# Output stage of a two-block model: order of the weight splits, banks of the last tile's transposes, order of its two products

**Trace summary.** One profiled execution on the slowest core, in us unless ns is written; L12 is line 12 of the kernel. 1 busy time (PEld: TensorE's weight loads), 2 busy tenths in 40 slices (PEclk: granted clock), 3 DMA queues, 4 the chain that ended last, 5 costly groups with the idle time before them and its releaser, 6 DMA issues. The chain is left out here.

```text
span 3796.1 us, 42807 instructions
## 1 busy us (share of the span) xinstructions
PE 3522.5 (93%) x17364; PEld 2847.5 (75%) x17364; DVE 1710.9 (45%) x2507; ACT 1103.9 (29%) x1857; POOL 510.8 (13%) x620
## 2 busy tenths in 40 slices
PE   7978789899999997999999989999998899889997
PEld 6864368688888886888888877777676689767786
DVE  3254544444444447444444443232133377633333
ACT  4222432211111114111111133333243466532222
POOL 1705100000000002000000003101101156211212
PEclk9986889899999998999999999999998899999998
DMA  3110032511111123311111124333232453321210
GB/s 85 50 45 0 6 117 90 182 50 50 50 46 44 45 67 118 98 50 51 46 43 45 39 95 156 99 132 108 90 118 76 136 123 92 134 100 55 71 56 23
DMA packets 211612, 292.58 MB, mean 77 GB/s; under 512 B 20824, under 2 KB 151408, under 8 KB 209368
## 3 DMA queue, kind: packets, MB, share of 16 engines
q1 hardware_dynamic: 200088, 253.76, 22.1%
q0 software_dynamic: 8480, 27.43, 1.9%
q10 hardware_dynamic: 2848, 8.64, 0.6%
HBM read 226.20 MB, written 66.25 MB: 77 GB/s over the span
## 5 line engine op out<-in xcount | busy, mean ns | idle before, releaser
L134 PE MATMUL bank<-n_hi,gate_up_lo 128*128 128x512 f32 x1408 | 547.8, 389 | 0.0
L136 PE MATMUL bank<-n_hi,gate_up_hi 128*128 128x512 f32 x1408 | 547.7, 389 | 0.0
L135 PE MATMUL bank<-n_lo,gate_up_hi 128*128 128x512 f32 x1408 | 547.7, 389 | 0.0
L1465 DVE TENSOR_TENSOR ff_acc<-ff_acc,bank 128x1024 f32<-128x1024 f32 x352 | 418.1, 1218 | 27.4 <-PE bank L136 4.6
L1453 DVE TENSOR_TENSOR quarter<-quarter,bank 128x512 f32<-128x512 f32 x88 | 60.5, 688 | 625.2 <-PE bank L136 612.0
L136 PEld LDWEIGHTS bank<-n_hi,gate_up_hi 128*128 128x128 f32 x1408 | 264.3, 188 | 54.9
L134 PEld LDWEIGHTS bank<-n_hi,gate_up_lo 128*128 128x128 f32 x1408 | 264.3, 188 | 54.8
L135 PEld LDWEIGHTS bank<-n_lo,gate_up_hi 128*128 128x128 f32 x1408 | 264.3, 188 | 54.7
L134 PE MATMUL bank<-down_hi,ff_lo 128*128 128x512 f32 x704 | 276.8, 393 | 17.0 <-DVE ff_acc L1465 8.5
L135 PE MATMUL bank<-down_lo,ff_hi 128*128 128x512 f32 x704 | 275.7, 392 | 0.0
L136 PE MATMUL bank<-down_hi,ff_hi 128*128 128x512 f32 x704 | 275.5, 391 | 0.0
(11 more groups left out here) (356 smaller groups left out, 7214.1 us busy)
## 6 DMA issues: line engine op xcount, KB each, us to landing
pw_stage<-in_w_in SPq DMA_DIRECT2D x52, 512.0 KB, 4.6
quarter<-in_w_gate SPq DMA_DIRECT2D x44, 512.0 KB, 4.1
quarter<-in_w_up SPq DMA_DIRECT2D x44, 512.0 KB, 5.4
quarter<-in_w_down SPq DMA_DIRECT2D x44, 512.0 KB
quarter<-h SPq DMA_DIRECT2D x33, 512.0 KB, 3.8
x_ring<-in_x SPq DMA_DIRECT2D x16, 512.0 KB, 3.5
x_res<-in_x SPq DMA_DIRECT2D x16, 512.0 KB, 3.5
h<-x_res ACTq DMA_DIRECT2D x16, 512.0 KB, 2.6
```

Source lines behind the costliest of these rows:

```text
L134: e.matmul(out, lhs[1], rhs[0], start=first, stop=False)
L135: e.matmul(out, lhs[0], rhs[1], start=False, stop=False)
L136: return e.matmul(out, lhs[0], rhs[0], start=False, stop=last)
L1465: e.tensor_tensor(both, both, banks[pair][:, :, :], ALU.add).then_inc(*added.up())
```

**Timings so far.**

| what | value |
| --- | --- |
| times of three executions | 3796.07, 3802.05, 3781.72 us |
| profiled execution, its time and its span | 3797.85 us, span 3796.1 us |
| PE busy in the span, mean granted clock | 3522.5 us (93%), 0.958 |
| first transpose of the stage / end of the span | 3300.94 us / 3796.1 us |
| PE busy in 3420 to 3700 us, granted clock | 271.86 of 280.00 us, 1.00 |
| granted clock in 3314 to 3328, 3328 to 3342, 3342 to 3352, 3352 to 3357 us | 1.00, 0.84, 0.50, 0.73 |
| granted clock in 3740 to 3757, 3757 to 3765, 3765 to 3772, 3772 to 3782 us | 1.00, 0.74, 0.57, 1.00 |
| 8 transposes of 128x128 (line 148) at 3320.06 us | 1.03 us |
| bias addition (line 2762), sigmoid (line 2706), 128x512, on the last chain | 0.70, 0.64 us |

**Task.**

```python
mix = jnp.concatenate([att, gla], axis=-1) @ w_out[i]        # (2048,1024) @ (1024,1024)
r = DEEPNORM_ALPHA * h + mix
ple_gate = jax.nn.sigmoid(r @ w_ple_gate[i] + b_ple_gate[i]) # (2048,1024) @ (1024,1024)
r = r + ple_gate * (p[i] @ w_ple[i])                         # (2048,256) @ (256,1024)
h = layer_norm(r, ln_g[i], ln_b[i])                          # the output
```

**Change tried.** What is done in another order or elsewhere.

Twelve weight pieces instead of eight are split ahead of the tile loop (piece 0 ahead of the first tile's parts), and the other six behind tile 0's `w_out` product. The last tile's transposes write banks 4, 5 and 0 instead of 6, 7 and 2, and ScalarE and VectorE split them ahead of the end of tile 14; the ends of tiles 14 and 15 move one iteration later. For the last tile the gate product comes ahead of the `w_ple` product, and VectorE instead of GpSimd multiplies by `ln_g` and adds `ln_b`.

```diff
+        EARLY = 12
+        def r_bank(m, g_):
+            return 4 + g_ if m == NT - 1 else 6 + g_
+        def p_bank(m):
+            return 0 if m == NT - 1 else 2
+        def ending(n):
+            return [n - 1] if 1 <= n < NT - 1 else [NT - 2] if n == NT else [NT - 1] * (n > NT)
...
 def sync(e):
-                    e.wait_ge(*shifted(n))
+                    e.wait_ge(*(shifted(n) if n < NT else last_shifted(1)))
 def gpsimd(e):
-            for n in range(NT):
+            for n in range(NT - 1):
 def scalar(e):
+            split(0)
             for g_ in range(2):
                 half_high(x_hi, 4 + g_, m_turned, 0, g_, m_high)
-            for j in range(KT):
+            for j in range(1, EARLY):
                 split(j)
-            for n in range(NT + 1):
+            for n in range(NT + 2):
...
-                        half_high(y_hi, 6 + g_, r_turned, n - 1, g_, r_high)
+                        half_high(y_hi, r_bank(m, g_), r_turned, m, g_, r_high)
...
-                if n == 1:
-                    for j in range(KT + KP + 4, NWP):
-                        split(j)
                 if n + 1 < NT:
                     for g_ in range(2):
                         half_high(x_hi, 4 + g_, m_turned, n + 1, g_, m_high)
                 if n == 0:
-                    for j in range(KT, KT + KP + 4):
+                    for j in range(EARLY, NWP):
                         split(j)
-                if n >= 1:
-                    m = n - 1
+                for m in ending(n):
...
 def vector(e):   (splits, banks and ending(n) as in scalar)
                         e.wait_ge(*sigm(k))
+                        e.wait_ge(*ple_mm(k))
                         e.tensor_tensor(g[:, h, :], g[:, h, :], bank(2 + h), ALU.mult).then_inc(
                             *gated.up())
...
+            e.wait_ge(*normed(NT))
+            e.tensor_tensor(r[:, (NT - 1) % NR, :], r[:, (NT - 1) % NR, :], lg, ALU.mult).then_inc(
+                *last_scaled.up())
+            e.wait_ge(*last_scaled(1))
+            e.tensor_tensor(r[:, (NT - 1) % NR, :], r[:, (NT - 1) % NR, :], lb, ALU.add).then_inc(
+                *last_shifted.up())
 def tensor(e):
+            def ple(m):
+                e.wait_ge(*p_low(m + 1))
...
+                    if m:
+                        e.wait_ge(*gated(2 * (m - 1) + h + 1))
+                    contraction(e, bank(2 + h), [(p_hi[:, k, :], p_lo[:, k, :]) for k in range(KP)],
+                                [(q_hi[:, k, cs], q_lo[:, k, cs]) for k in range(KP)]).then_inc(
+                        *ple_mm.up())
+            def gate(m):
+                for h in range(2):
+                    cs = slice(h * W5, (h + 1) * W5)
+                    if h == 0:
+                        e.wait_ge(*r_low(2 * m + 2))
+                    if m == NT - 1:
+                        e.wait_ge(*biased(2 * (m - 1) + h + 1))
...
+                        done = products(e, bank(6 + h), (y_hi[:, k, :], y_lo[:, k, :]),
+                                        (g_hi[:, k, cs], g_lo[:, k, cs]), k == 0, k == KT - 1)
+                    done.then_inc(*gate_mm.up())
...
-                        if m:
+                        if m == NT - 1:
+                            e.wait_ge(*m_low(2 * NT))
+                        elif m:
                             e.wait_ge(*biased(2 * (m - 1) + g_ + 1))
-                        turns(e, bank(6 + g_), [r[:, m % NR, k * P:(k + 1) * P]
+                        turns(e, bank(r_bank(m, g_)), [r[:, m % NR, k * P:(k + 1) * P]
...
-                    if m:
+                    if m and m < NT - 1:
                         e.wait_ge(*gated(2 * (m - 1) + 1))
-                    turns(e, bank(2), [pin[:, m % 3, k * P:(k + 1) * P] for k in range(KP)],
+                    turns(e, bank(p_bank(m)), [pin[:, m % 3, k * P:(k + 1) * P] for k in range(KP)],
                           ident).then_inc(*p_turned.up())
...
+                    parts = (gate, ple) if n == NT else (ple, gate)
+                    for part in parts:
+                        part(n - 1)
```

More of the change, by code:

```diff
@@ L2599, in output_block @@
         (m_low, r_low, p_low, w_low, r_mixed, biased, gated, r_gated, stats, mv_made, ms_made, rstd,
-         shift) = c.events("dve", 13)
+         shift, last_scaled, last_shifted) = c.events("dve", 15)
         scaled, shifted = c.events("pool", 2)
@@ L2679, in split @@
                 e.activation(pieces[j][0], raw(j), ACT.Copy).then_inc(*w_high.up())
+            split(0)
             for g_ in range(2):
                 half_high(x_hi, 4 + g_, m_turned, 0, g_, m_high)
-            for j in range(KT):
+            for j in range(1, EARLY):
                 split(j)
-            for n in range(NT + 1):
-                if n >= 1:
+            for n in range(NT + 2):
+                if 1 <= n <= NT:
+                    m = n - 1
                     for g_ in range(2):
-                        half_high(y_hi, 6 + g_, r_turned, n - 1, g_, r_high)
+                        half_high(y_hi, r_bank(m, g_), r_turned, m, g_, r_high)
                     e.wait_ge(*p_turned(n))
-                    e.activation(p_hi[:, :, :], bank(2)[:, 0:KP * P].rearrange(
+                    e.activation(p_hi[:, :, :], bank(p_bank(m))[:, 0:KP * P].rearrange(
                         "p (j c) -> p j c", j=KP), ACT.Copy).then_inc(*p_high.up())
-                if n == 1:
-                    for j in range(KT + KP + 4, NWP):
-                        split(j)
                 if n + 1 < NT:
@@ L2706, in scalar @@
                         e.activation(g[:, h, :], g[:, h, :], ACT.Sigmoid).then_inc(*sigm.up())
-                    e.wait_ge(*ms_made(n))
+                    e.wait_ge(*ms_made(m + 1))
                     e.activation(mv[:, i, 1:2], mv[:, i, 1:2], ACT.Sqrt).then_inc(*root.up())
-                    e.wait_ge(*shift(n))
+                    e.wait_ge(*shift(m + 1))
                     e.activation(r[:, x, :], r[:, x, :], ACT.Identity, scale=rl[:, i, 0:1],
@@ L2718, in half_low @@
                          hi[:, ks, :]).then_inc(*done.up())
-            for g_ in range(2):
-                half_low(x_hi, x_lo, 4 + g_, m_high, 0, g_, m_low)
             def split(j):
@@ L2725, in split @@
                 low_part(e, lo, raw(j), hi).then_inc(*w_low.up())
-            for j in range(KT):
+            split(0)
+            for g_ in range(2):
+                half_low(x_hi, x_lo, 4 + g_, m_high, 0, g_, m_low)
+            for j in range(1, EARLY):
                 split(j)
-            for n in range(NT + 1):
+            for n in range(NT + 2):
                 if n < NT:
@@ L2738, in vector @@
                                                ALU.add).then_inc(*r_mixed.up())
-                if n >= 1:
+                if 1 <= n <= NT:
+                    m = n - 1
                     for g_ in range(2):
-                        half_low(y_hi, y_lo, 6 + g_, r_high, n - 1, g_, r_low)
+                        half_low(y_hi, y_lo, r_bank(m, g_), r_high, m, g_, r_low)
                     e.wait_ge(*p_high(n))
-                    low_part(e, p_lo[:, :, :], bank(2)[:, 0:KP * P].rearrange(
+                    low_part(e, p_lo[:, :, :], bank(p_bank(m))[:, 0:KP * P].rearrange(
                         "p (j c) -> p j c", j=KP), p_hi[:, :, :]).then_inc(*p_low.up())
-                if n == 1:
-                    for j in range(KT + KP + 4, NWP):
-                        split(j)
                 if n + 1 < NT:
@@ L2775, in vector @@
                     e.bn_aggr(mv[:, i, :], st6[:, i, :]).then_inc(*mv_made.up())
-                    e.wait_ge(*mv_made(n))
+                    e.wait_ge(*mv_made(m + 1))
                     e.tensor_scalar(mv[:, i, 1:2], mv[:, i, 1:2], 1.0, LN_EPS, ALU.mult,
                                     ALU.add).then_inc(*ms_made.up())
-                    e.wait_ge(*root(n))
+                    e.wait_ge(*root(m + 1))
                     e.reciprocal(rl[:, i, 0:1], mv[:, i, 1:2]).then_inc(*rstd.up())
-                    e.wait_ge(*rstd(n))
+                    e.wait_ge(*rstd(m + 1))
                     e.scalar_tensor_tensor(rl[:, i, 1:2], mv[:, i, 0:1], -1.0, rl[:, i, 0:1],
                                            ALU.mult, ALU.mult).then_inc(*shift.up())
+            e.wait_ge(*normed(NT))
[4 more added lines that the diff above has]
+                *last_shifted.up())
         def tensor(e):
@@ L2794, in turn_mix @@
                         *m_turned.up())
+            def ple(m):
+                e.wait_ge(*p_low(m + 1))
+                if m == 0:
+                    e.wait_ge(*w_low(KT + KP))
+                for h in range(2):
[6 more added lines that the diff above has]
+            def gate(m):
+                for h in range(2):
+                    cs = slice(h * W5, (h + 1) * W5)
+                    if h == 0:
+                        e.wait_ge(*r_low(2 * m + 2))
+                    if m == NT - 1:
+                        e.wait_ge(*biased(2 * (m - 1) + h + 1))
```

(6 more changed lines are left out.)

**Forecast.** The prediction took TensorE's standing still at both ends of the stage as the loss, with the busy middle unchanged. Begin 16 us and end 10 us sum to 26 us (0.7%), giving 3770 us, range 3756 to 3785.

**Effect.** The kernel now needs 0.59% less time.

The changed kernel takes 3762.71 us (median of nine executions, 3746.51 to 3772.63) against 3790.68 us for the kernel before (nine, 3776.84 to 3802.05). The ratio is 0.9941 with a 95% interval of 0.9921 to 0.9960: 0.59% less, some 22 us by the ratio and 28 us by the medians. The profiled execution took 3753.44 us, its span is 3751.6 us.

What follows compares the result with a forecast made beforehand.

Steps and rivals of the forecast that it cites:

- begin: first product starts earlier: At the stage's begin: splitting weight piece 0 earlier was to give 1 us.
- begin: wait for the third tile's mix: At the stage's begin: TensorE's 13.43 us wait for the third tile's mix was to become some 1.5 us, saving 12 us.
- begin: half clock behind that wait: Eight turns after the mix wait took 1.97 us, 1.03 at full clock; without the long stop about 3 us saved.
- end: gap ahead of the last tile's products: From tile 14's last gate matmul to tile 15's first product: 8.5 us was to become 3.8 us, 4.7 us saved.
- end: half clock behind the gap: Last tile: 13 matmuls behind the gap take 0.43 instead of 0.24 us; up to 3 us, of which 2 counted.
- end: last bias addition and sigmoid hidden: Last tile: the last bias addition and sigmoid were to hide behind the `w_ple` product, saving 1.3 us.
- end: VectorE for GpSimd: Last tile: two VectorE operations of about 1.2 us were to replace GpSimd's 2.34 us each, saving 2.3 us.
- the forecast's rival: At tile 0: earlier splits hold VectorE, its addition comes late, TensorE stops, clock falls; about 3802 us; slower given 0.04.

**Why the prediction was right, and where a term was not.**

The forecast was 3770 us, 26 us below the kernel before, in a range of 3756 to 3785 us. The measured median is 3762.71 us, and the stage itself shrank by 24.6 us (495.16 to 470.57 us in the two profiles). The main cause of the measured gain is at the stage's begin: TensorE no longer waits 13.4 us for the third tile's mix (1.4 us are left), which with the clock that then does not fall and an earlier start makes 16.1 us. The end of the stage gave the other 8.5 us.

How near the time itself came is in part luck. The forecast was reckoned from 3796 us, the median of three executions; nine gave 3790.68 us, and executions of one kernel differ by 25 us, as much as the change is worth. The forecast gave a gain of over 0.5% a chance of 0.70; the interval of the measured gain, 0.40 to 0.79%, does not decide on which side of 0.5% it lies. The terms below, read from the stage alone, are the better test.

| term | forecast, us | measured in the two profiles, us |
| --- | --- | --- |
| begin: first product starts earlier | 1 | 0.9 at the second tile's first matmul |
| begin: wait for the third tile's mix | 12 | 12.0 (13.43 to 1.40) |
| begin: half clock behind that wait | 3 | 3.2 (408.0 to 404.8 from the mix's transposes to tile 14's last gate matmul) |
| end: gap ahead of the last tile's products | 4.7 | 5.1 (8.54 to 3.47) |
| end: half clock behind the gap | 2 | 1.1 (0.3 against other executions, see below) |
| end: last bias addition and sigmoid hidden | 1.3 | 0.0 |
| end: VectorE for GpSimd | 2.3 | 2.3 |
| sum | 26 | 24.6 |

*The begin was read rightly as a queue, not as a lack of split pieces.* SyncE issues transfers in the order of its program; the mix of tile 2 stood behind three constant rows, whose place was free only after the last splits. The step was tested from the other side: with no piece split earlier and this one transfer moved ahead of the rows, the kernel took 440.0 us to tile 14's last gate matmul (455.7 before, 439.6 changed), though the last pieces were split just as late. With the earlier splits alone it took 439.9 us. In all five profiled kernels in which the mix goes out earlier that stretch took 439.6 to 440.0 us; the 455.7 us are of one execution. So the late splits were harmful only through the transfer they held.

*The half clock.* The forecast let the clock's loss vanish with the stop at the begin, and it did: granted 1.00 in 3308 to 3322 us, where before it was 0.50 behind the stop. At the end a gap remains, with 2.4 us of idle time after the transposes where it was 6.9 us, and some matmuls still run at 1.2 GHz: three of the first five behind the gap took 0.23 us, the seven behind those five 0.43 us. Together 54 matmuls took 14.15 us against 12.3 at 0.227 us each, so 1.9 us are still lost, where 3.0 us were (60 matmuls in 16.66 us). The forecast wrote up to 3 us for 13 matmuls, which by its own 0.43 and 0.24 us are 2.5 us, and counted 2 us of gain; between these two executions it was 1.1 us. Even that is not clear of chance: in two other profiled kernels, whose end is that of the kernel before, the 60 matmuls took 15.80 and 15.88 us, and against these the gain is 0.3 us and the whole stage's 23.8 us.

*The step that failed: "the last bias addition and sigmoid hide behind the `w_ple` product".* For the last tile the change puts the gate product ahead of the `w_ple` product, so that adding half 1's bias and its sigmoid could run beside the latter. The step looked at TensorE's order alone. VectorE's program adds the bias of half 0, waits for half 0's `w_ple` product, gates half 0, and only then adds half 1's bias. So TensorE's critical part lost six matmuls (1.4 us), and VectorE's chain behind it grew from 2.8 to 4.2 us: nothing gained. With both bias additions of the last tile put ahead of that wait, the chain took 2.87 us and the end 29.66 instead of 30.99 us: the 1.3 us were real and were lost to the order on VectorE. The Trainium skill's page "TensorE: Matmul & The Clock Gate", in the section "Architectural detail: the array is 16× 32×32, not 1× 128×128", states that ScalarE and VectorE work strictly first in, first out; the trace agrees: half 1's gate product was finished before the `w_ple` product began, yet its bias addition of 0.69 us started only at 3739.65 us, behind the first half's gating.

*The gap at the last tile.* The forecast put its gain down to splitting the last tile's transposes before tile 14 is finished. With the free banks kept and the old order restored, the gap was 8.21 us and the end 36.84 us: the order is the cause, the banks are what it needs, since the transposes can then go without waiting for tile 14's bias additions, which now come behind them. That the old banks would not allow the new order is read from the program; no run tried it.

*GpSimd against VectorE.* For the last multiplication and addition forecast and trace agree: 2.34 us each became 1.24 and 1.23 us. The Trainium skill's page "Trainium Architecture — The Big Picture", section "The five engines, in one table", calls GpSimd twice as slow as VectorE at streaming elementwise work; the trace shows 1.9 times for these two.

What the forecast's rival needed, tile 0's addition held back so long by the early splits that TensorE stops, did not happen: the early pieces wait for their loads (2.24 us once), tile 0's first addition starts 18.3 us after the first transpose instead of 13.8, and TensorE, which needs it only for the second tile's product at 20.8 us, waits 1.73 us ahead of that product where it waited 1.57 us before, in both for the low part of that tile's mix.

**What to carry to other kernels.**

Where an engine waits for a transfer, look at what stands ahead of that transfer in the issuing queue and what that in turn waits for: here one transfer moved ahead of three rows is worth as much at the begin as splitting pieces earlier (15.7 against 15.8 us). When the order of two products is swapped to hide work, write down the order on the engine that does the hidden work too; a wait in its program can put the hidden work behind the product. And where executions differ by more than the change, cut the span at an instruction ahead of which the code is the same, and compare lengths from there.

**What was not expected of the hardware.**

The code ahead of this stage is the same in all six profiled kernels (the two compared here and four variants of them), yet the stage's first transpose came at 3300.94, 3281.03, 3294.36, 3282.40, 3277.06 and 3303.21 us. Most of the difference arises in one stretch near 300 us, where TensorE is busy most of the time in each. In windows of 300 to 340 us, the kernel before:

```profile
300.00:340.00 40.00, 37.25 (x102) 20.41 (x102) 13.99 (x35) 6.15 (x13) 15.01 (x22) 0.50 0.00 0
```

and the kernel after:

```profile
300.00:340.00 40.00, 35.19 (x178) 20.97 (x177) 26.50 (x60) 10.42 (x24) 27.31 (x39) 1.00 0.00 1
```

At a granted clock of 0.50 (1.2 GHz) 102 matmuls were recorded in 40 us, at 1.00 (2.4 GHz) 178. The same fetches on either side of the stretch show what that is worth: the one ahead of it (line 621) goes out at 265.47 us before and 264.59 us after, the next one (line 910) at 412.36 and 390.44 us, so that 21 us arise between them. The low level lasted to about 345 us in two executions, to about 325 us in another and ended before 300 us in three. The six first transposes fall in the same order as that: 3300.9 and 3303.2 us, 3294.4 us, and 3277.1 to 3282.4 us. What makes the clock rise early in some executions and late in others was not tried.
